# A second expansion by seven products: the first blocks of the last contraction rounded by quarters, and two of its weight sums kept elsewhere

## The chip, the core and the metric

The kernel runs on one core of a Trainium2 chip. The metric is the device time of one execution in microseconds (us), here the median of three runs. The engines named below are TensorE (PE, matmuls; PEld is its weight load), VectorE (DVE), ScalarE (ACT), GpSimd (POOL) and SyncE (SP, which issues the DMAs). SBUF is the ordinary on-chip memory; PSUM, in eight banks of 128 x 512 words, is the memory that TensorE writes.

## The reference

Two transformer blocks run one after the other on 512 tokens of width 1024. The first has neighbourhood attention, a state-space scan and a gated MLP with a convolution. The second has windowed attention and a SwiGLU; the change touches only the SwiGLU:

```python
def swiglu(h, w_in, w_out):                 # h 512 x 1024, w_in 1024 x 5632, w_out 2816 x 1024
    a, b = jnp.split(h @ w_in, 2, axis=-1)
    return (jax.nn.silu(a) * b) @ w_out
...
    h = rmsnorm(x, ffn_norm_pre[i]) * (1.0 + sc2) + sh2
    y = swiglu(h, ffn_w_in[i], ffn_w_out[i])
    x = x + g2 * rmsnorm(y, ffn_norm_post[i])
```

All tensors are float32. The multiplication by `w_in` is called the second expansion, the one by `w_out` the last contraction.

## The kernel before

**Blocks and parts.** Weights come in blocks of 128 x 2048 words (1 MB), numbered through the program; block b lands in `w_raw[b % 2]`. Every float32 operand is split in two rounded parts: the high part is a copy into a rounded type (ScalarE, `w_hi`), the low part is the value minus the high part (`w_lo`), and a product is three matmuls (high by high, high by low, low by high). Outside the second expansion `high` (L281) rounds a whole block in one instruction, and `low` (L290) makes its low part in four instructions of 512 columns on GpSimd, all of which count as one step of the semaphore `lo_done`.

**The second expansion** is blocks 59 to 80, 22 tiles of the hidden layer. Blocks 59 and 60 are multiplied plainly (L297; their gating on VectorE is L2583). The twenty tiles n = 0 to 19 (blocks 61 to 80) are done by a Strassen-like scheme: a tile's 2 x 2 quarters of weights and activations are combined, so that seven products p = 0 to 6 of twelve 128 x 256 matmuls replace eight (`seven`, L1749). Four weight sums are needed, made by VectorE: `sum1` (L2535), `sum2` (L2537), `sum4` (L2544), `sum3` (L2545). They lie in PSUM banks 0, 1, 2 and 3; a copy of quarter 2 (`a21`, made by ScalarE, L2113) lies in bank 7. Each of the seven weight operands ("slots") is rounded by ScalarE (L2107) and gets its low part from GpSimd (slots 0, 2, 6; L1371) or from VectorE (slots 1, 3, 4, 5; L2549). Four sums of activations ("turned sums", L2604 to L2609, 128 x 1024) are split once: ScalarE L2145, low parts of 2 and 0 on GpSimd (L1375), of 1 and 3 on VectorE (L2602).

**Putting products together.** ScalarE copies products 0 and 4 out of PSUM (L2117). VectorE adds: `left_gate` (L2555, after product 2), `third_sum` (L2561, after product 3), `right_gate` (L2566, after product 5), `left_value` (L2570, after product 6). GpSimd adds two more (L1380, L1382). ScalarE applies SiLU (L2121) and VectorE multiplies into the hidden layer (L2577). PE may not start product 5 before `third_sum` of the same tile.

**What sets the order.** Each engine has a list written out by hand, and counting semaphores join them. While PE works on tile n, the others prepare tile n + 1: slot p of tile n + 1 reuses the buffer of slot p of tile n, so ScalarE rounds it when product p of tile n has been used (`half_used`). A turn of VectorE's list is `dve_turn`, of ScalarE's `act_turn`, of GpSimd's `pool_turn`. Block n + 2 is loaded when all low parts of GpSimd of tile n are done.

**The last contraction** is blocks 81 to 91 (`down_rows`, matmuls L356). Its first block needs three things: the hidden tiles split in h_hi (ScalarE, L2158) and h_lo (`hidden_low`, VectorE, L2389), the high part of block 81 (ScalarE, one instruction of 2048 columns, L2161, after product 3 of the last tile), and its low part (GpSimd, L290, behind GpSimd's own additions of the last tile). The products of its second half of tokens also need the last hidden tile.

## Time and profile before

| | |
|---|---|
| median of 3 runs | 1332.73 us (1330.62 to 1333.67) |
| profiled execution | 1336.58 us, its span 1334.8 us, mean granted clock 0.98 |
| PE busy | 1279.5 us (96%) |
| VectorE, ScalarE, GpSimd busy | 706.2 (53%), 625.3 (47%), 604.3 us (45%) |
| the twenty tiles of seven products | from 1003.0 to 1202.3 us |
| the last contraction's matmuls | from 1207.4 us on |

All positions are microseconds from the start of the span. A row of the timeline gives start, duration, engine, line and operation, and in brackets how long the engine had been idle before it and what released it. A duration runs to the end of the pipeline, so rows of one engine can overlap: matmuls of 256 columns start every 0.116 us and show 0.28 us each.

### The profile page before, as it was taken

How to read it: one execution, taken by the hardware profiler on the slowest of the kernel's cores; microseconds unless marked ns; L12 is line 12 of the kernel's file. 1: busy time of each engine (PE TensorE's matmuls, PEld its weight loads, DVE VectorE, ACT ScalarE, POOL GpSimd, SP SyncE). 2: the span in 40 equal slices, each digit the busy share in tenths (PEclk: the TensorE clock that was granted, in tenths of full speed). 3: DMA queues.
4: the chain of work that ended last, by engine and by line, in shares of the span. 5: the costliest groups of instructions: out<-in, count | busy, mean ns of one | idle time of the engine just before them, and what ended most of it. 6: DMA issues, size and time to landing. Idle time of an engine off the chain costs nothing.

```text
span 1334.8 us, 20078 instructions
## 1 busy us (share of the span) xinstructions
PE 1279.5 (96%) x7184; PEld 1061.4 (80%) x7184; DVE 706.2 (53%) x1326; ACT 625.3 (47%) x1113; POOL 604.3 (45%) x516
## 2 busy tenths in 40 slices
PE   8999999999999999999999999999989999998998
PEld 1688888676787888888888778766868999996886
DVE  2576652668436444443532371686368888871113
ACT  3712445686335323322323464687375656552232
POOL 0334243268243544444655824354515555545561
PEclk9999999899898999999999989899999999999999
DMA  9417548041142555555323412110302232332221
GB/s 391 184 67 257 207 149 175 0 149 43 64 165 105 203 189 189 193 194 202 139 93 110 156 64 87 40 49 33 126 1 96 94 123 96 104 116 95 94 95 63
DMA packets 27405, 166.80 MB, mean 125 GB/s; under 512 B 2976, under 2 KB 5280, under 8 KB 8656
## 3 DMA queue, kind: packets, MB, share of 16 engines
q1 hardware_dynamic: 25328, 151.31, 32.6%
q10 hardware_dynamic: 2016, 14.68, 3.0%
q8 instruction: 38, 0.62, 0.2%
q14 instruction: 23, 0.19, 0.0%
HBM read 163.85 MB, written 6.32 MB: 127 GB/s over the span
## 4 chain that ended last, share of the span: by engine, by line
PE 83%; DVE 7%; ACT 4%; DMA 3%; issue 2%; POOL 1%; SPq 0%; ACTq 0%; DVEq 0%; POOLq 0%
PE bank L297 38%; PE bank L1749 14%; PE bank L356 12%; PE bank L333 6%; DMA ada_ring<-ada_dram 2%; DVE ada_ring L2196 1%; PE bank L1441 1%; PE bank L1413 1%; PE bank L569 1%; PE bank L583 1%; PE bank L760 1%; PE bank L555 1%; DVE arena L2261 1%; DMA w_raw<-w_dram 1%; PE bank L736 1%
## 5 line engine op out<-in xcount | busy, mean ns | idle before, releaser
L290 POOL TENSOR_TENSOR w_lo<-w_raw,w_hi 128x512 fp32r<-128x512 f32 x248 | 343.7, 1417 | 463.8 <-ACT w_hi L281 463.8
L297 PE MATMUL bank<-h_hi,w_hi 128*128 128x512 f32 x768 | 305.0, 397 | 7.0 <-DVE h_lo L472 4.3
L297 PE MATMUL bank<-h_lo,w_hi 128*128 128x512 f32 x768 | 302.5, 394 | 0.0
L297 PE MATMUL bank<-h_hi,w_lo 128*128 128x512 f32 x768 | 302.2, 394 | 0.0
L281 ACT ACTIVATE w_hi<-w_raw 128x2048 fp32r<-128x2048 f32 x65 | 124.5, 1915 | 216.4 <-PE bank L297 91.0
L297 PEld LDWEIGHTS bank<-h_hi,w_hi 128*128 128x128 f32 x768 | 146.3, 190 | 38.3 <-issue 7.1
L297 PEld LDWEIGHTS bank<-h_hi,w_lo 128*128 128x128 f32 x768 | 146.3, 190 | 31.0
L297 PEld LDWEIGHTS bank<-h_lo,w_hi 128*128 128x128 f32 x768 | 146.3, 190 | 29.2
L1371 POOL TENSOR_TENSOR w_lo<-w_raw,w_hi 128x512 fp32r<-128x512 f32 x60 | 79.0, 1317 | 102.8 <-ACT w_hi L2107 102.8
L1749 PE MATMUL bank<-arena_rounded,w_hi 128*128 128x256 f32 x640 | 113.3, 278 | 0.2 <-DVE w_lo L2549 0.2
L2389 DVE TENSOR_TENSOR h_lo<-arena,h_hi 128x1024 fp32r<-128x1024 f32 x22 | 31.8, 1455 | 137.1 <-ACT h_hi L1943 129.8
L1749 PEld LDWEIGHTS bank<-arena_rounded,w_hi 128*128 128x128 f32 x640 | 97.4, 189 | 0.6 <-DVE w_lo L2549 0.4
L2215 DVE SCALAR_TENSOR_TENSOR arena<-bank,params,arena 128x511 f32<-128x511 f32 (+1 forms) x36 | 25.4, 704 | 132.9 <-ACT arena L1918 111.4
L1749 PE MATMUL bank<-arena_rounded,w_lo 128*128 128x256 f32 x320 | 88.5, 277 | 0.0
L356 PE MATMUL bank<-w_hi,h_hi 128*128 128x512 f32 x176 | 69.4, 394 | 5.1 <-POOL w_lo L290 5.1
L1749 PE MATMUL bank<-h_hi,w_hi 128*128 128x256 f32 x240 | 67.6, 282 | 2.8 <-DVE ada_ring L2561 2.8
L356 PE MATMUL bank<-w_hi,h_lo 128*128 128x512 f32 x176 | 69.0, 392 | 0.0
L356 PE MATMUL bank<-w_lo,h_hi 128*128 128x512 f32 x176 | 69.0, 392 | 0.0
L1749 PE MATMUL bank<-h_hi,w_lo 128*128 128x256 f32 x240 | 67.6, 282 | 0.0
L1749 PE MATMUL bank<-h_lo,w_hi 128*128 128x256 f32 x240 | 67.2, 280 | 0.0
L2549 DVE TENSOR_TENSOR w_lo<-bank,w_hi 128x512 fp32r<-128x512 f32 x80 | 54.8, 688 | 23.3 <-ACT w_hi L2107 20.0
L2107 ACT ACTIVATE w_hi<-bank 128x512 fp32r<-128x512 f32 x80 | 47.6, 597 | 41.5 <-PE bank L1749 33.9
(315 smaller groups left out, 2545.9 us busy)
## 6 DMA issues: line engine op xcount, KB each, us to landing
w_raw<-w_dram SPq DMA_DIRECT2D x92, 1024.0 KB, 4.8
ada_ring<-ada_dram SPq DMA_DIRECT2D x30, 1024.0 KB, 4.8
ada_ring<-ada_dram ACTq DMA_DIRECT2D x14, 1024.0 KB, 4.9
arena<-ada_dram SPq DMA_DIRECT2D x4, 1024.0 KB, 9.5
arena<-x_dram SPq DMA_DIRECT2D x2, 2048.0 KB, 11.6
bias_copies<-bias_rows SPq DMA_DIRECT2D x1, 4096.0 KB, 17.7
arena<-bias_copies SPq DMA_DIRECT2D x4, 768.0 KB, 5.7
ada_ring<-rpb_dram SPq DMA_DIRECT2D x16, 128.0 KB, 9.2
```

Of the source, the lines that this page charges most:

```text
L281: nc.scalar.activation(w_hi[b % 2][:], w_raw[b % 2][:], ACT.Copy).then_inc(hi_done, 1)
L290: last = nc.gpsimd.tensor_tensor(w_lo[b % 2][:, part], w_raw[b % 2][:, part], w_hi[b % 2][:, part], ALU.subtract)
L297: last = nc.tensor.matmul(bank[:, :], w[:, ft, k, :], x[:, k, :], start=k == first and m == 0, stop=k == final and m == 2)
L333: last = nc.tensor.matmul(ps[f][:, :], w[:, k, f, :], x[:, 2 * gslot + k, :], start=bank_free is not None and k == 0 and m == 0, stop=False)
L356: last = nc.tensor.matmul(ps[2 * t + h][:, :], x[:, slot + k, part], w[n][:, k, cols], start=start and m == 0, stop=stop and m == 2)
L555: last = nc.tensor.matmul(bank[:, 256 * part:256 * part + 256], q1[rows, j, t * 128:(t + 1) * 128], keys, start=True, stop=True)
L1371: nc.gpsimd.tensor_tensor(slot_part[1][p], slot_source(n, p), slot_part[0][p], ALU.subtract).then_inc(lo_done, 1)
L1749: last = nc.tensor.matmul(out, w[:, k], x[:, k], start=k == 0 and m == 0, stop=k == 3 and m == 2)
L2107: nc.scalar.activation(slot_part[0][p], slot_source(n, p), ACT.Copy).then_inc(hi_done, 1)
L2215: link(nc.vector.scalar_tensor_tensor(out=buf[:, 1:n], in0=src[:, 0:n - 1], scalar=w[:, 0, m], in1=buf[:, 1:n], op0=ALU.mult, op1=ALU.add))
L2389: nc.vector.tensor_tensor(h_lo[:, slot:slot + 2, :], HID[:, chunk, :], h_hi[:, slot:slot + 2, :], ALU.subtract)\
L2549: nc.vector.tensor_tensor(slot_part[1][p], slot_source(n, p), slot_part[0][p], ALU.subtract).then_inc(seven_low, 1)
```

## The change

The routines for the seven products are put into functions that take a `Stage` object. Only one stage is made, for the second expansion, so this alone changes no instruction. What changes:

1. **Places of the sums.** `sum4` goes to SBUF (`y_squares`), `sum3` overwrites `a21` in bank 7. Banks 2 and 3 are no longer used for sums, and `sum4` and `sum3` of tile 0 no longer wait for the plain block 60. The next copy of `a21` waits for VectorE's low part of slot 3. `sum4` waits for GpSimd's low part of slot 5.
2. **Who makes low parts.** Slot 5 moves from VectorE to GpSimd in every tile. The low part of turned sum 3 moves from VectorE to GpSimd.
3. **Order on VectorE.** `left_gate` stands ahead of the low part of slot 1.
4. **Blocks 81 and 82 by quarters.** ScalarE rounds each in four instructions of 512 columns, each as soon as the product that used that buffer is done. VectorE makes the low part of block 81, between its other work; GpSimd makes that of block 82.

```diff
-        sum1, sum2, sum4, sum3, a21 = (ps[k][:, :] for k in (0, 1, 2, 3, 7))
+        sum1, sum2, sum3, a21, sum4 = ps[0][:, :], ps[1][:, :], ps[7][:, :], ps[7][:, :], ysq_buf[:, :]
+        BY_POOL, BY_DVE = {0: 1, 2: 2, 5: 3, 6: 4}, {1: 1, 3: 2, 4: 3}
...
+            def pool_turn(st, n, i=0, weigh=True):
+                low_slot(st, n + 1, 0, i)
+                low_slot(st, n + 1, 2, i)
+                if st.conv and weigh:
+                    weighed(st, n - 1, i)
+                more_sums(st, n, i)
+                low_slot(st, n + 1, 5, i)
+                low_slot(st, n + 1, 6, i)
...
+            def last_act_turn(st):
+                b = st.first + SEVENS
+                for p in range(7):
+                    used = st.used + 7 * 19 + p + 1
+                    if p == 0:
+                        snapshot(st, 19, p, st.p1_copy)
+                    if p == 4:
+                        snapshot(st, 19, p, st.p5_copy)
+                    if p == 6:
+                        if st.conv:
+                            center_tap(st, 19)
+                        else:
+                            gate_silu(st, 19)
+                    quarter_high(b + p // 4, p % 4, used)
...
+            def last_sums(st, n, i=0):
+
+                if n:
+                    dve.wait_ge(lo_done, st.low + 4 * (n - 1) + BY_POOL[5] + 8 * i)
+                dve.wait_ge(w_sum, 80 * st.order + 4 * n + 2 + 8 * i)
...
+                def quarter_low(q):
+                    dve.wait_ge(hi_done, high_after(b - 1) + q + 1)
+                    part = slice(512 * q, 512 * q + 512)
+                    return nc.vector.tensor_tensor(w_lo[b % 2][:, part], w_raw[b % 2][:, part], w_hi[b % 2][:, part], ALU.subtract)
+
+                quarter_low(0)
+                third_sum(st, 19)
+                split(0)
+                quarter_low(1)
+                split(1)
+                quarter_low(2)
+                dve.wait_ge(lo_done, low_after(b - 1))
+                quarter_low(3).then_inc(lo_done, 1)
+                right_gate(st, 19)
+                left_value(st, 19)
+                finish(st, 19)
```

How the lists read at three places. First VectorE at the start of the seven products, from the first plain gating to `third_sum` of tile 0; before:

```order
L2583 TENSOR_TENSOR arena<-ada_ring,bank1 128x512 [waits half_used,tap_silu]
L2535 TENSOR_TENSOR bank0<-w_raw1,bank7 128x512 [waits a21_copied]
L2537 TENSOR_TENSOR bank1<-bank0,w_raw1 128x512 [waits w_sum]
L2602 TENSOR_TENSOR arena_rounded<-arena,arena_rounded 128x1024 [waits t_high] x2
L2549 TENSOR_TENSOR w_lo1<-bank1,w_hi1 128x512 [waits hi_done]
L2583 TENSOR_TENSOR arena<-ada_ring,bank3 128x512 [waits half_used,tap_silu]
L2544 TENSOR_TENSOR bank2<-w_raw1,bank1 128x512 [waits tile_free,w_sum]
L2545 TENSOR_TENSOR bank3<-w_raw1,bank7 128x512
L2549 TENSOR_TENSOR w_lo1<-bank3,w_hi1 128x512 [waits hi_done]
L2549 TENSOR_TENSOR w_lo0<-bank0,w_hi0 128x512 [waits hi_done]
L2549 TENSOR_TENSOR w_lo0<-bank2,w_hi0 128x512 [waits hi_done]
```

and now, at the same place (line numbers are those of the changed kernel):

```order
L2299 TENSOR_TENSOR bank1<-bank0,w_raw1 128x512 [waits w_sum]
L2306 TENSOR_TENSOR y_squares<-w_raw1,bank1 128x512 [waits w_sum]
L2307 TENSOR_TENSOR bank7<-w_raw1,bank7 128x512
L2382 TENSOR_TENSOR arena_rounded<-arena,arena_rounded 128x1024 [waits t_high]
L2311 TENSOR_TENSOR w_lo1<-bank1,w_hi1 128x512 [waits hi_done]
L2311 TENSOR_TENSOR w_lo1<-bank7,w_hi1 128x512 [waits hi_done]
L2753 TENSOR_TENSOR arena<-ada_ring,bank3 128x512 [waits half_used,tap_silu]
L2311 TENSOR_TENSOR w_lo0<-bank0,w_hi0 128x512 [waits hi_done]
...
L2306 TENSOR_TENSOR y_squares<-w_raw0,bank1 128x512 [waits w_sum,lo_done]
L2307 TENSOR_TENSOR bank7<-w_raw0,bank7 128x512
L2317 TENSOR_TENSOR ada_ring<-bank5,ada_ring 128x512 [waits seven_snap,half_used]
L2311 TENSOR_TENSOR w_lo1<-bank1,w_hi1 128x512 [waits hi_done]
```

The two last sums of tile 0 now come ahead of the turned sum and of the plain gating, one turned low part is gone, and the sums of tile 1 wait for GpSimd (`lo_done`). Then GpSimd at the same place; before:

```order
L1371 TENSOR_TENSOR w_lo1<-w_raw1,w_hi1 128x512 [waits hi_done]
L1375 TENSOR_TENSOR arena_rounded<-arena,arena_rounded 128x1024 [waits t_high] x2
L1371 TENSOR_TENSOR w_lo1<-w_raw1,w_hi1 128x512 [waits hi_done]
L1371 TENSOR_TENSOR w_lo0<-w_raw1,w_hi0 128x512 [waits hi_done]
L1395 UNCONDITIONAL_BRANCH
```

and now:

```order
L1339 TENSOR_TENSOR w_lo1<-w_raw1,w_hi1 128x512 [waits hi_done]
L1343 TENSOR_TENSOR arena_rounded<-arena,arena_rounded 128x1024 [waits t_high] x2
L1339 TENSOR_TENSOR w_lo1<-w_raw1,w_hi1 128x512 [waits hi_done]
L1343 TENSOR_TENSOR arena_rounded<-arena,arena_rounded 128x1024 [waits t_high]
L1339 TENSOR_TENSOR w_lo0<-y_squares,w_hi0 128x512 [waits hi_done]
L1339 TENSOR_TENSOR w_lo0<-w_raw1,w_hi0 128x512 [waits hi_done]
```

A third turned low part and slot 5 (out of `y_squares`) stand ahead of slot 6. Last, VectorE at the end of the seven products, from the gating of tile 18; before:

```order
L2577 TENSOR_TENSOR arena<-ada_ring 128x512 [waits seven_more,seven_sum,tap_silu]
L2389 TENSOR_TENSOR h_lo<-arena,h_hi 128x1024 [waits g_hi]
L2555 TENSOR_TENSOR ada_ring<-bank5,ada_ring 128x512 [waits seven_snap,half_used]
L2561 TENSOR_TENSOR ada_ring<-bank6,ada_ring 128x256 [waits seven_sum,half_used]
L2389 TENSOR_TENSOR h_lo<-arena,h_hi 128x1024 [waits g_hi]
L2566 TENSOR_TENSOR ada_ring<-bank6,ada_ring 128x256 [waits seven_more,half_used]
```

and now:

```order
L2343 TENSOR_TENSOR arena<-ada_ring 128x512 [waits seven_more,seven_sum,tap_silu]
L2317 TENSOR_TENSOR ada_ring<-bank5,ada_ring 128x512 [waits seven_snap,half_used]
L2396 TENSOR_TENSOR w_lo1<-w_raw1,w_hi1 128x512 [waits hi_done]
L2323 TENSOR_TENSOR ada_ring<-bank6,ada_ring 128x256 [waits seven_sum,half_used]
L2609 TENSOR_TENSOR h_lo<-arena,h_hi 128x1024 [waits g_hi]
L2396 TENSOR_TENSOR w_lo1<-w_raw1,w_hi1 128x512 [waits hi_done]
L2609 TENSOR_TENSOR h_lo<-arena,h_hi 128x1024 [waits g_hi]
L2396 TENSOR_TENSOR w_lo1<-w_raw1,w_hi1 128x512 [waits hi_done]
L2396 TENSOR_TENSOR w_lo1<-w_raw1,w_hi1 128x512 [waits hi_done,lo_done]
L2328 TENSOR_TENSOR ada_ring<-bank6,ada_ring 128x256 [waits seven_more,half_used]
```

Four low parts of block 81 stand between the additions, and both splits of hidden tiles come after `left_gate` of the last tile.

## Rows read from the trace of the kernel before

**Rows 1.** Stages (by windows): time, busy of PE, PEld, DVE, ACT, POOL (instructions); granted clock; DMA.
```profile
1050.00:1100.00 50.00, 50.00 (x433) 50.00 (x432) 42.26 (x68) 29.48 (x56) 26.64 (x26) 1.00 0.32 111
1240.00:1335.00 95.00, 89.35 (x392) 73.06 (x390) 22.15 (x31) 28.14 (x36) 40.56 (x28) 0.99 0.24 89
```

**Rows 2.** Waits of PE over the span: waiting, releasing line, total us, times, longest.
```profile
PE bank L356 <- POOL w_lo L290: 5.1, 1, 5.1
...
PE bank L1749 <- DVE ada_ring L2561: 2.8, 1, 2.8
```

**Rows 3.** Timeline of PE, start of the seven products.
```profile
1003.02 0.28 PE L1749 MATMUL bank<-h_hi,w_hi 128*128 128x256 f32 x1
...
1007.75 0.50 PE L1749 MATMUL bank<-arena_rounded,w_hi 128*128 128x256 f32 x2 [0.24 <-DVE w_lo L2549]
1013.86 0.36 PE L1749 MATMUL bank<-h_hi,w_hi 128*128 128x256 f32 x1 [2.81 <-DVE ada_ring L2561]
```

**Rows 4.** Timeline of VectorE, start, and one steady turn of tiles 1 and 2.
```profile
996.96 6.78 DVE L2602 TENSOR_TENSOR arena_rounded<-arena,arena_rounded 128x1024 fp32r<-128x1024 f32 x2
...
1005.04 0.70 DVE L2544 TENSOR_TENSOR bank<-w_raw,bank 128x512 f32<-128x512 f32 x1
...
1013.29 0.42 DVE L2561 TENSOR_TENSOR ada_ring<-bank,ada_ring 128x256 f32<-128x256 f32 x1
...
1017.29 0.69 DVE L2535 TENSOR_TENSOR bank<-w_raw,bank 128x512 f32<-128x512 f32 x1
...
1018.74 0.69 DVE L2544 TENSOR_TENSOR bank<-w_raw,bank 128x512 f32<-128x512 f32 x1
...
1027.05 0.69 DVE L2535 TENSOR_TENSOR bank<-w_raw,bank 128x512 f32<-128x512 f32 x1
```

**Rows 5.** Timeline of ScalarE in the same stretch.
```profile
994.84 3.89 ACT L2145 ACTIVATE arena_rounded<-arena 128x1024 fp32r<-128x1024 f32 x4
...
1006.37 1.57 ACT L2107 ACTIVATE w_hi<-bank 128x512 fp32r<-128x512 f32 x3 [6.15 <-DVE bank L2545]
...
1015.57 0.60 ACT L2107 ACTIVATE w_hi<-bank 128x512 fp32r<-128x512 f32 x1 [1.94 <-PE bank L1749]
```

**Rows 6.** Timeline of GpSimd in the same stretch.
```profile
996.91 5.75 POOL L1375 TENSOR_TENSOR arena_rounded<-arena,arena_rounded 128x1024 fp32r<-128x1024 f32 x2 [2.52 <-ACT arena_rounded L2145]
...
1017.80 1.30 POOL L1371 TENSOR_TENSOR w_lo<-w_raw,w_hi 128x512 fp32r<-128x512 f32 x1 [2.69 <-ACT w_hi L2107]
```

**Rows 7.** The turned low parts by source line: ns min/median/max, starts.
```profile
L2602 DVE TENSOR_TENSOR arena_rounded<-arena,arena_rounded x2: 3410/3428/3445, 997.0 to 1000.3; 128x1024 fp32r<-128x1024 f32 x2
L1375 POOL TENSOR_TENSOR arena_rounded<-arena,arena_rounded x2: 2415/2895/3375, 996.9 to 999.3; 128x1024 fp32r<-128x1024 f32 x2
```

**Rows 8.** Timeline around the end of the seven products, all engines.
```profile
1198.23 1.92 ACT L2161 ACTIVATE w_hi<-w_raw 128x2048 fp32r<-128x2048 f32 x1 [1.90 <-PE bank L1749]
...
1198.57 1.21 DVE L2389 TENSOR_TENSOR h_lo<-arena,h_hi 128x1024 fp32r<-128x1024 f32 x1
...
1200.49 0.74 POOL L1380 TENSOR_TENSOR ada_ring<-ada_ring 128x256 f32<-128x256 f32 x1 [5.46 <-ACT ada_ring L2117]
...
1201.88 6.62 POOL L290 TENSOR_TENSOR w_lo<-w_raw,w_hi 128x512 fp32r<-128x512 f32 x5
...
1202.07 0.28 PE L1749 MATMUL bank<-arena_rounded,w_lo 128*128 128x256 f32 x1
1207.41 0.77 PE L356 MATMUL bank<-w_hi,h_hi 128*128 128x512 f32 x1 [5.06 <-POOL w_lo L290]
```

**Rows 9.** Windows around three idle stretches of PE, columns as in rows 1.
```profile
852.00:854.00 2.00, 0.37 (x4) 0.13 (x2) 1.28 (x2) 1.07 (x3) 0.00 (x0) 1.00 0.01 4
...
855.20:858.60 3.40, 3.13 (x12) 1.41 (x11) 2.71 (x11) 3.06 (x13) 2.29 (x4) 0.51 0.00 0
...
1013.00:1014.00 1.00, 0.14 (x1) 0.17 (x2) 0.90 (x3) 0.63 (x2) 1.00 (x2) 1.00 1.01 426
...
1207.00:1210.00 3.00, 2.59 (x6) 2.14 (x7) 0.00 (x0) 0.00 (x0) 3.00 (x4) 0.50 0.49 137
```

More of the change, by code:

```diff
@@ L35 @@
 B_QKV, B_O, B_UP2, B_DOWN2, B_END = 49, 55, 59, 81, 92
-SEVEN0, SEVENS = B_UP2 + 2, 20
+SEVENS, FIRSTS = 20, (B_UP2 + 2,)
+QUARTERED = tuple(b + SEVENS + k for b in FIRSTS for k in range(2))
 def sevens_before(b):
-    return min(max(b - SEVEN0, 0), SEVENS)
+    return sum(min(max(b - first, 0), SEVENS) for first in FIRSTS)
 def used_after(b):
@@ new lines, in pool_sevens @@
+            def pool_sevens(st):
+                low_slot(st, 0, 0)
+                low_turned(st, 2)
+                low_turned(st, 0)
+                low_slot(st, 0, 2)
+                low_turned(st, 3)
+                low_slot(st, 0, 5)
+                low_slot(st, 0, 6)
+                pool_turn(st, 0, weigh=False)
+                pool_turn(st, 1)
+                with pool.Fori(0, 8) as i:
+                    pool_turn(st, 2, i)
+                    pool_turn(st, 3, i)
+                pool_turn(st, 18)
+                if st.conv:
+                    weighed(st, 18)
+                more_sums(st, 19)
+                b = st.first + SEVENS + 1
+                for q in range(4):
+                    if q == 3 and st.conv:
+                        weighed(st, 19)
+                    pool.wait_ge(hi_done, high_after(b - 1) + q + 1)
+                    if q == 3:
+                        pool.wait_ge(lo_done, low_after(b - 1))
+                    part = slice(512 * q, 512 * q + 512)
+                    last = nc.gpsimd.tensor_tensor(w_lo[b % 2][:, part], w_raw[b % 2][:, part], w_hi[b % 2][:, part], ALU.subtract)
+                last.then_inc(lo_done, 1)
@@ new lines, in turned_highs, with act_sevens @@
+            def turned_highs(st, ks):
+                for k in ks:
+                    t = TURNED[k]
+                    act.wait_ge(t_sum, 4 * st.order + max(k, t) + 1)
+                    nc.scalar.activation(t_parts[t][0], st.h_sums[:, t], ACT.Copy).then_inc(t_high, 1)
+            def act_sevens(st, plain):
+                act.wait_ge(aff_done, 32 if not st.conv else 16)
+                copy_a21(st, 0)
+                high_slot(st, 0, 0)
+                plain(0)
+                turned_highs(st, range(4))
+                for p in (1, 2, 3):
+                    high_slot(st, 0, p)
+                plain(1)
+                for p in (4, 5, 6):
+                    high_slot(st, 0, p)
+                copy_a21(st, 1)
+                act_turn(st, 0, silu=False)
+                act_turn(st, 1)
+                with act.Fori(0, 8) as i:
+                    act_turn(st, 2, i)
+                    act_turn(st, 3, i)
+                act_turn(st, 18, copy=False)
+                last_act_turn(st)
@@ new lines, in last_sums, with low_slot @@
+            def last_sums(st, n, i=0):
+                if n:
+                    dve.wait_ge(lo_done, st.low + 4 * (n - 1) + BY_POOL[5] + 8 * i)
+                dve.wait_ge(w_sum, 80 * st.order + 4 * n + 2 + 8 * i)
+                nc.vector.tensor_tensor(sum4, st.raw(n, 1), sum2, ALU.subtract).then_inc(w_sum, 1)
+                nc.vector.tensor_tensor(sum3, st.raw(n, 0), a21, ALU.subtract).then_inc(w_sum, 1)
+            def low_slot(st, n, p, i=0):
+                dve.wait_ge(hi_done, st.high + 7 * n + p + 1 + 14 * i)
+                nc.vector.tensor_tensor(st.part[1][p], st.source(n, p), st.part[0][p], ALU.subtract).then_inc(seven_low, 1)
@@ new lines, in finish, with dve_turn @@
+            def finish(st, n, i=0):
+                if st.conv:
+                    outer(st, n)
+                else:
+                    gated_sums(st, n, i)
+            def dve_turn(st, n, i=0):
+                if n:
+                    left_value(st, n - 1, i)
+                first_sums(st, n + 1, i)
+                last_sums(st, n + 1, i)
+                if n:
+                    finish(st, n - 1, i)
+                left_gate(st, n, i)
+                low_slot(st, n + 1, 1, i)
+                third_sum(st, n, i)
+                low_slot(st, n + 1, 3, i)
+                low_slot(st, n + 1, 4, i)
+                right_gate(st, n, i)
@@ new lines, in dve_sevens @@
+            def dve_sevens(st, plain, split, turns):
+                turned_sums(st)
+                plain(0)
+                first_sums(st, 0)
+                last_sums(st, 0)
+                dve.wait_ge(t_high, 4 * st.order + 1)
+                nc.vector.tensor_tensor(t_parts[1][1], st.h_sums[:, 1], t_parts[1][0], ALU.subtract).then_inc(seven_low, 1)
+                low_slot(st, 0, 1)
+                low_slot(st, 0, 3)
+                plain(1)
+                low_slot(st, 0, 4)
+                turns()
+                left_value(st, 18)
+                finish(st, 18)
+                left_gate(st, 19)
+                b = st.first + SEVENS
+                def quarter_low(q):
+                    dve.wait_ge(hi_done, high_after(b - 1) + q + 1)
+                    part = slice(512 * q, 512 * q + 512)
+                    return nc.vector.tensor_tensor(w_lo[b % 2][:, part], w_raw[b % 2][:, part], w_hi[b % 2][:, part], ALU.subtract)
[10 more added lines that the diff above has]
+                finish(st, 19)
```

470 lines of the change are left out of this document (223 added, 247 removed).

## The prediction

> **What bounds the kernel now.** I read first the windows by stage [rows 1]: in the middle of the seven products PE is busy for all of 50.00 us, VectorE for 42.26 and GpSimd for 26.64, and in the last contraction PE is busy for 89.35 of 95 us, the rest being the ending. So PE's own work sets the time here, and only what leaves PE idle can be won or lost. Next I read PE's waits [rows 2]. In the part that the change touches two matter: 5.1 us ahead of the last contraction, for GpSimd's low part of block 81, and 2.8 us in tile 0, for `third_sum`. The steady tiles have none. One tile takes 9.76 us (the first sum starts at 1017.29 and again at 1027.05 [rows 4]), 1.39 us a product.
>
> **The wait in tile 0.** Seven products start at 1003.02, product 5 at 1013.86 [rows 3]; five products at 1.39 would have it at 1010.0, so about 3.9 us are lost (0.24 and 2.81 are shown as idle; the rest is that a matmul's row lasts longer than its turn). It waited for `third_sum`, which runs at 1013.29 for 0.42 us [rows 4], plus 0.15 until PE starts. Going back: VectorE spends 6.78 us from 996.96 on two turned low parts and reaches the last sums of tile 0 at 1005.04 [rows 4], behind the plain block whose banks they use; ScalarE is idle 6.15 us for them [rows 5].
>
> Why 6.78 us, when another low part of 128 x 1024 takes 1.21 [rows 8]? GpSimd ran its two at the same time, in 5.75 us [rows 6]. Singly [rows 7]: GpSimd's first took 2.42 us, its second 3.38; VectorE's took 3.41 and 3.45. The first of GpSimd is the free one; VectorE's first began 0.05 us behind it and ended about 1 us after it; GpSimd's second lost that 1 us; VectorE's second ended about 1 us after that. So two such instructions, both with all operands in SBUF, do not run side by side: each waits for the other's instruction in flight, in turns. The Trainium skill ("SBUF — State Buffer", section "Who interferes with whom") says that whichever of VectorE and GpSimd has the shared port pair holds it for the whole instruction and the other fully blocks, also for a `tensor_tensor` with both inputs in SBUF. By that rule the trace agrees: 3.41 is 2.42 + 1.0. I use this below in both places.
>
> The new chain, from the same rows. VectorE: two sums take 1.45 us (1017.29 to 1018.74 [rows 4]), and the first two of tile 0 still end at 996.96, where the turned low parts began; the two last ones, 1.3 more with their semaphore, leave it free at 998.4. Its one turned low part waits for GpSimd's first (996.91 + 2.42 = 999.3) and ends at 1000.4. Slots 1 and 3 follow until 1001.7, 0.6 to 0.7 each; their high parts are there, since ScalarE is done with the turned sums at 998.7 [rows 5]. The plain gating waits for block 60, whose last matmul stands ahead of 1003.02 [rows 3], and ends at 1003.9, slot 4 at 1004.6, the first two sums of tile 1 at 1007.0. GpSimd: its second turned low part 1002.7, slot 2 at 1004.0 (1.30 each [rows 6]), third turned low part 1006.4, slot 5 at 1007.7. For that slot the sums of tile 1 now wait. So: 1007.8, two sums to 1009.1, `left_gate` 1009.7, slot 1 at 1010.4 (its high part, 0.6 on ScalarE behind `sum4`, is done at 1009.3), `third_sum` 1010.85, PE at 1011.0. Gain 13.86 - 11.0 = **2.8 us**. The bound above: PE loses nothing, 3.9. Below: GpSimd's queue slips by the 2.4 us of one more turned low part, 0.4. I take 2.8, since every duration in it has a row. What is late next is GpSimd's slot 5, then the two sums.
>
> **The steady tiles, at nothing.** VectorE loses one low part a tile (0.6 us), which nobody waited for. GpSimd gains one (1.30): four and two additions of 0.74 are 6.7 of 9.76 us. Place: ScalarE rounds slot 5 from 1015.57 to 1016.2 [rows 5], GpSimd stands idle until 1017.80 [rows 6], the new one fits from 1016.25 to 1017.55. So slot 6 is not moved, nor the load behind it. `sum4` runs at 1018.74 [rows 4]: 1.2 us after the low part that it now waits for. The other new wait (copy of `a21` for slot 3) is met a product earlier. `left_gate` ahead of slot 1 swaps two instructions of 0.6 that both precede `third_sum`. Where `sum4` and `sum3` lie costs nothing: each still reads one operand from PSUM. If the 0.25 us ahead of slot 6 is overrun, the load has to be later by more than ScalarE's copy of `a21` waits before anything shows.
>
> **The end.** PE's last matmul of tile 19 starts at 1202.07, the contraction's first at 1207.41 [rows 8]: 5.2 us lost. GpSimd started the low part at 1201.88, after its additions at 1200.49, and needs about 5.3 us for four quarters. Now VectorE does it, by quarters. Tile 19 begins at 1202.2 - 9.76 = 1192.4, so its products 0 to 3 end at 1193.8, 1195.2, 1196.6 and 1198.0, and the four high parts follow them by about a microsecond. VectorE's list in the old time: `left_gate`, after product 2, until 1197.5, quarter 0 until 1198.1, `third_sum` until 1198.6 (as before, where the split follows at 1198.57), split 0 until 1199.8, quarter 1 until 1200.4. Here GpSimd comes in: ScalarE's copy of product 4 no longer stands behind a 1.92 us instruction [rows 8], so its additions begin at 1200.1. With turns as above: addition to 1201.1, split 1 to 1202.3, addition to 1203.0, quarter 2 to 1203.6, GpSimd's first quarter of block 82 to 1204.9, quarter 3 to 1205.5, PE at 1205.6. Gain **1.8 us**. If VectorE never waited, 1200.4 + 1.2 + 0.6 + 0.6 gives 1202.8, PE at 1203.0: gain 4.4. If VectorE waited for one more GpSimd quarter (1.3), 0.5. I take 1.8. `right_gate`, SiLU and the last gating come after quarter 3, until about 1207.2; they are needed for the second token half of block 81, 24 matmuls of 0.23 us (89.35 by 392 [rows 1]) after PE's start, at 1211. GpSimd ends block 82 at about 1210, needed 48 matmuls after PE's start, at 1216.5. Blocks 83 on move with PE.
>
> **The clock.** After the 5.06 us idle PE ran six matmuls at granted 0.50 (1.2 GHz) [rows 9], 2.59 us that at 2.4 GHz would be 1.3. After the 2.81 us idle in tile 0 the granted clock stayed 1.00, but after a stretch near 853 with PE busy for 0.37 of 2 us it was about 0.50 for over 3 us [rows 9]. So a gap of the expected 3.4 us may or may not lower it, and I count nothing; if it stays up, 1.3 more. The Trainium skill ("TensorE: Matmul & The Clock Gate", section "HAM oscillation — how this bites in real kernels") puts the harmful idle gap at over about 3.4 us; by that the 2.81 us agrees, the stretch at 853 does not, and the sum would be 1.3 larger or not, on the edge.
>
> **Sum.** 2.8 + 1.8 = 4.6 us off the profiled 1336.58 us (span 1334.8 and 1.8 around it): 1332.0. The median of the runs stands 3.85 lower, 1332.73, so 1332.73 - 4.6 = **1328.1 us**, 0.35% faster.
>
> **Rivals.**
> A. Turns at both places, as above: 1328.1; with 0.5 to 1.3 either way 1326.7 to 1330. For it: four durations in rows 7 that only turns explain. Chance 0.56.
> B. VectorE is held up less at the end, or the clock stays up: gain at the end 3.1 (1.8 + 1.3) to 5.7 (4.4 + 1.3), total 5.9 to 8.5: 1326.8 to 1324.2. For it: block 82 may land late, so that GpSimd's quarter comes after quarter 3 (1.3 us less). Against: GpSimd's two additions come in any case. Chance 0.26.
> C. One of the two waits stays: GpSimd's longer list makes `third_sum` as late as before, or VectorE's end list ends at 1207. Gain 1.8 to 2.8 or less: 1330 to 1332.5. Against: it needs 2 us that no row has. Chance 0.13.
> D. Slower: GpSimd becomes the pace of the steady tiles. Its slot 5 is now ahead of `sum4`, of the high part of slot 1 and in the end of product 1. It decides from the point where that low part ends later than 1018.74 in the tile of rows 4, 1.2 us later than worked out; then each us is paid in 18 tiles. Half a microsecond over would be 9 us, less the 4.6: 1337. Against: GpSimd is idle 2.69 us at just this place [rows 6] and 3 us of every tile remain. Chance 0.05.
>
> **How the numbers follow.** A change under 0.2% (2.7 us) can't be told from none here: faster means below 1330.07. A gives faster in nine of ten (0.50), B always (0.26), C in a third (0.04): 0.80. Same: the rest of A and of C, 0.15. Slower 0.05. The range reaches from inside B (1324.5) to C (1331.5), leaving out part of C, of B's end, and D.
>
> **What would show it.** Right: PE's wait in tile 0 falls to 1 us or less and its releaser is still `third_sum`; VectorE's turned low part lasts over 2 us; VectorE's split 1 and quarters 2 and 3 last visibly longer than 1.2 and 0.6 us, each with a GpSimd instruction in flight; PE's idle ahead of the contraction is about 3.3 us, released by VectorE. Steady tiles at 9.76 us. Wrong: an idle below 1.5 us at the end (then VectorE did not take turns), a GpSimd low part of slot 5 as releaser of `sum4` in the steady tiles, or tiles longer than 9.8 us.

## The result and the profile after

| | before | changed |
|---|---|---|
| median of 11 runs each, one chip | 1333.67 us (1330.62 to 1336.51) | 1327.47 us (1322.36 to 1329.14) |
| ratio, with its 95% interval | | 0.9949 [0.9936, 0.9963] |
| profiled execution, its span | 1336.58, 1334.8 us | 1324.79, 1323.0 us |
| VectorE, GpSimd busy | 706.2, 604.3 us | 693.1, 631.4 us |

The changed kernel is 0.51% faster, 6.8 us by the ratio (6.2 us by the medians); 1328.1 us was predicted, 4.6 us less than before. The two profiled executions differ by 11.8 us. Where these lie:

| stretch (from the PE timelines) | before | changed | predicted gain | gain |
|---|---|---|---|---|
| first matmul of the seven products to product 5 of tile 0 | 10.84 | 7.53 | 2.8 | 3.3 |
| from there to the last matmul of tile 19 | 188.22 | 188.21 | 0 | 0.0 |
| last matmul of tile 19 to the first of the last contraction | 5.34 | 2.94 | 1.8 | 2.4 |
| first to last matmul of the last contraction | 121.55 | 120.17 | 0 (1.3 if the clock stays up) | 1.4 |
| the four together | | | 4.6 | 7.1 |
| start of the span to the first matmul of the seven products | 1003.02 | 998.33 | 0 | 4.7 |

The last row is not counted as the change's: the medians give 6.2 us and the ratio 6.8, which the 7.1 us of the four stretches fill by themselves, and the experiments below, which share the part ahead of the seven products with the changed kernel, begin them anywhere from 999.1 to 1001.7 us. In this pair of profiles the granted clock was down less often there in the execution of the changed kernel (a mean of 0.72 and 0.76 in the windows from 136 to 142 and from 337 to 344 us before, 1.00 in both after).

The waits of PE that answer to [rows 2] (releasing line, total us, times, longest):

```profile
PE bank L356 <- DVE w_lo L2396: 2.7, 1, 2.7
PE bank L1629 <- DVE ada_ring L2323: 0.4, 1, 0.4
```

5.1 us have become 2.7, released by VectorE instead of GpSimd, and 2.8 have become 0.4, with the same releaser, `third_sum`. The timeline of PE at the places of [rows 3] and at the end of [rows 8] (start, us, engine, line, operation, in brackets the idle time before and its releaser):

```profile
998.33 0.28 PE L1629 MATMUL bank<-h_hi,w_hi 128*128 128x256 f32 x1
...
1005.85 0.36 PE L1629 MATMUL bank<-h_hi,w_hi 128*128 128x256 f32 x1 [0.39 <-DVE ada_ring L2323]
...
1194.07 0.28 PE L1629 MATMUL bank<-arena_rounded,w_lo 128*128 128x256 f32 x1
1197.00 0.47 PE L356 MATMUL bank<-w_hi,h_hi 128*128 128x512 f32 x1 [2.66 <-DVE w_lo L2396]
```

VectorE at the start, against [rows 4]:

```profile
992.40 0.69 DVE L2306 TENSOR_TENSOR y_squares<-w_raw,bank 128x512 f32<-128x512 f32 x1
...
993.60 2.12 DVE L2382 TENSOR_TENSOR arena_rounded<-arena,arena_rounded 128x1024 fp32r<-128x1024 f32 x1
...
1002.89 0.69 DVE L2306 TENSOR_TENSOR y_squares<-w_raw,bank 128x512 f32<-128x512 f32 x1 [0.71 <-POOL w_lo L1339]
...
1004.10 0.68 DVE L2317 TENSOR_TENSOR ada_ring<-bank,ada_ring 128x512 f32<-128x512 f32 x1
1004.70 0.68 DVE L2311 TENSOR_TENSOR w_lo<-bank,w_hi 128x512 fp32r<-128x512 f32 x1
1005.29 0.41 DVE L2323 TENSOR_TENSOR ada_ring<-bank,ada_ring 128x256 f32<-128x256 f32 x1
```

and GpSimd, against [rows 6]:

```profile
992.22 5.76 POOL L1343 TENSOR_TENSOR arena_rounded<-arena,arena_rounded 128x1024 fp32r<-128x1024 f32 x2 [2.52 <-ACT arena_rounded L1940]
...
999.20 2.41 POOL L1343 TENSOR_TENSOR arena_rounded<-arena,arena_rounded 128x1024 fp32r<-128x1024 f32 x1
1001.57 1.29 POOL L1339 TENSOR_TENSOR w_lo<-y_squares,w_hi 128x512 fp32r<-128x512 f32 x1
```

`sum4` of tile 0 (L2306) now runs at 992.40, 5.9 us ahead of PE's first product, where before it ran 2.0 us behind it. VectorE's turned low part lasts 2.12 us where the free one takes 1.21 [rows 8]: it waited for GpSimd's. The sums of tile 1 wait 0.71 us for GpSimd's slot 5 (L1339, ends at 1002.86), then come two sums, `left_gate`, slot 1 and `third_sum`: the chain of the prediction.

The end, against [rows 8]. VectorE:

```profile
1191.69 0.69 DVE L2396 TENSOR_TENSOR w_lo<-w_raw,w_hi 128x512 fp32r<-128x512 f32 x1
1192.29 1.76 DVE L2609 TENSOR_TENSOR h_lo<-arena,h_hi 128x1024 fp32r<-128x1024 f32 x1
1193.98 2.88 DVE L2396 TENSOR_TENSOR w_lo<-w_raw,w_hi 128x512 fp32r<-128x512 f32 x2
```

and GpSimd in the same time:

```profile
1192.04 0.94 POOL L1348 TENSOR_TENSOR ada_ring<-ada_ring 128x256 f32<-128x256 f32 x1 [5.02 <-ACT ada_ring L1873]
1192.94 1.71 POOL L1350 TENSOR_TENSOR ada_ring<-ada_ring 128x256 f32<-128x256 f32 x1
1194.61 3.40 POOL L1394 TENSOR_TENSOR w_lo<-w_raw,w_hi 128x512 fp32r<-128x512 f32 x2
```

Quarters 2 and 3 (L2396, x2) take 2.88 us where two free ones take 1.3; split 1 takes 1.76 instead of 1.21; GpSimd's second addition takes 1.71 instead of 0.74. Both engines look fully busy between PE's end and start, and VectorE spends about half of its 4.6 us from split 1 on waiting for GpSimd. The windows there show PE idle, and then the clock (time; busy of PE, PEld, DVE, ACT, POOL; granted clock; DMA share; GB/s):

```profile
1196.00:1197.00 1.00, 0.00 (x0) 0.03 (x1) 1.00 (x2) 0.00 (x0) 1.00 (x2) 1.00 0.00 0
...
1197.00:1200.00 3.00, 3.00 (x13) 2.52 (x14) 1.21 (x3) 1.67 (x3) 2.55 (x3) 1.00 0.63 186
```

In [rows 9] the window of 3 us, of which PE worked 2.59, held six matmuls at granted 0.50; here thirteen at 1.00 (2.4 GHz).

### The profile page after: what moved, and what is told of

Read it like the earlier page. It is cut to its first block, busy times and chain, and to the rows that moved or that the text cites. A ratio compares the mean times of both kernels' runs of the same rounds, so it can differ in the third digit from the quotient of the medians.

```text
span 1323.0 us, 20093 instructions
## 1 busy us (share of the span) xinstructions
PE 1273.6 (96%) x7184; PEld 1057.2 (80%) x7184; DVE 693.1 (52%) x1309; ACT 626.9 (47%) x1119; POOL 631.4 (48%) x533
## 4 chain that ended last, share of the span: by engine, by line
PE 84%; DVE 6%; ACT 3%; DMA 3%; POOL 2%; issue 2%; SPq 0%; DVEq 0%; ACTq 0%
PE bank L297 39%; PE bank L1629 14%; PE bank L356 12%; PE bank L333 6%; DMA ada_ring<-ada_dram 2%; PE bank L1486 1%; DVE ada_ring L2416 1%; PE bank L1458 1%; PE bank L580 1%; PE bank L594 1%; PE bank L566 1%; DMA w_raw<-w_dram 1%; DVE arena L2481 1%; PE bank L771 1%; PE bank L747 1%
## 5 line engine op out<-in xcount | busy, mean ns | idle before, releaser
L290 POOL TENSOR_TENSOR w_lo<-w_raw,w_hi 128x512 fp32r<-128x512 f32 x240 | 336.1, 1432 | 457.3 <-ACT w_hi L281 457.3
L1339 POOL TENSOR_TENSOR w_lo<-w_raw,w_hi 128x512 fp32r<-128x512 f32 x60 | 78.1, 1304 | 69.0 <-ACT w_hi L1858 67.5
L2426 DVE CUSTOM_DVE_ANT_0 ada_ring<-ada_ring,arena 128x1024 f32<-128x1024 f32 x48 | 62.3, 1335 | 0.0
L1629 PEld LDWEIGHTS bank<-arena_rounded,w_lo 128*128 128x128 f32 x320 | 60.1, 188 | 0.0
```

The lines of the kernel that those rows point to most:

```text
L290: last = nc.gpsimd.tensor_tensor(w_lo[b % 2][:, part], w_raw[b % 2][:, part], w_hi[b % 2][:, part], ALU.subtract)
L1339: nc.gpsimd.tensor_tensor(st.part[1][p], st.source(n, p), st.part[0][p], ALU.subtract).then_inc(lo_done, 1)
L1629: last = nc.tensor.matmul(product_at[p], w[:, k], x[:, k], start=k == 0 and m == 0, stop=k == 3 and m == 2)
L2426: last = nc.vector.tensor_tensor_reduce(out=src, in0=src, in1=row2, scale=1.0, scalar=0.0, op0=ALU.mult, op1=ALU.add, accum_out=dots[:, 2 ...
```

## The experiments

My theory: three separate gains, each with its own cause. At the start the two last sums of tile 0 made early; at the end VectorE's quarters, held up by turns with GpSimd; and a clock that no longer falls behind a shorter gap. Each kernel below is the changed one with one edit. Lengths are read from the timeline of PE: "start" is the first matmul of the seven products to product 5 of tile 0, "sevens" its first to its last matmul, "gap" the idle step ahead of the contraction, "contraction" its first to its last matmul.

| kernel | start | sevens | gap | contraction | time: median, ratio to before |
|---|---|---|---|---|---|
| before | 10.84 | 199.06 | 5.34 | 121.55 | |
| changed | 7.53 | 195.74 | 2.94 | 120.17 | 1327.47, 0.9949 [0.9936, 0.9963] |
| 1 end undone | 7.52 | 195.73 | 5.32 | 121.58 | 1331.04, 0.9987 [0.9978, 0.9996] |
| 2 early sums undone | 9.49 | 199.22 | 2.94 | 120.21 | 1330.58, one run |
| 3 GpSimd kept away | 7.52 | 195.73 | 0.80 | 120.18 | 1326.28, one run |
| 4 copies in PSUM | 7.52 | 195.73 | 0.79 | 120.18 | 1324.77, one run |
| 5 turned low part back | 7.72 | 195.93 | 2.94 | 120.18 | 1326.75, one run |
| 6 an improved version | 7.11 | 195.66 | 0.11 | 120.10 | 1324.20, 0.9934 [0.9919, 0.9949] |
| 7 changed, again | 7.51 | 195.72 | 2.94 | 120.18 | 1325.66, 0.9951 [0.9937, 0.9966] |
| 8 start undone | 10.43 | 198.64 | 2.94 | 120.18 | 1329.10, 0.9974 [0.9961, 0.9986] |
| 9 slot 5 back on VectorE | 8.34 | 196.56 | 2.94 | 121.81 | 1328.18, one run |

Ratios are to the kernel before on the same chip, whose medians there were 1333.67 (changed), 1333.62 (1 to 4), 1332.65 (5 to 8) and 1333.22 us (9).

**1. The end undone.** Block 81 is rounded whole by ScalarE and gets its low part from GpSimd, as before.

```diff
-QUARTERED = tuple(b + SEVENS + k for b in FIRSTS for k in range(2))
+QUARTERED = ()
...
-                last_act_turn(st)
+                ...
+                nc.scalar.activation(w_hi[1][:], w_raw[1][:], ACT.Copy).then_inc(hi_done, 1)
...
-                quarter_low(0)
                 third_sum(st, 19)
-                split(0)
-                quarter_low(1)
                 split(1)
-                quarter_low(2)
-                dve.wait_ge(lo_done, low_after(b - 1))
-                quarter_low(3).then_inc(lo_done, 1)
```

> The changed kernel with the end of the seven products put back: blocks 81 and 82 rounded whole by ScalarE, both low parts by GpSimd; the start as changed. My theory: the two gains are separate, so from the first matmul of the seven products to product 5 of tile 0 stays near 7.5 us (before 10.84, changed 7.52), PE's loss ahead of the contraction goes back to about 5.3 us (changed 2.93) released by GpSimd, and after it the granted clock is about 0.5 for some microseconds, so that the contraction's matmuls take about 121.5 us from first to last start (changed 120.2). Time: 3.3 us under the kernel before, ratio 0.9975. Rival: the change of the start alone carries the gain and the quarters only shift a wait; then this kernel's ratio is near 0.995 like the changed kernel's.

```profile
PE bank L356 <- POOL w_lo L290: 5.0, 1, 5.0
```

The gap is back at 5.32 us with its old releaser, and the contraction is 1.4 us longer, its first 3 us at granted 0.52. The start stays as short as in the changed kernel. The end is worth 2.4 + 1.4 = 3.8 us by the traces. By the times the rest (the start alone) gives 0.9987, 1.7 us with 0.5 to 2.9 in the interval (the two medians differ by 2.6), where the trace gives 3.3: the expected ratio of 0.9975 lies just outside the interval, on the fast side, and the rival's 0.995 (all gain from the start) far outside.

**2. Only the early sums undone.** `sum4` and `sum3` of tile 0 come behind the plain gating again; the turned low part 3 stays on GpSimd.

```diff
                 first_sums(st, 0)
-                last_sums(st, 0)
...
                 low_slot(st, 0, 1)
-                low_slot(st, 0, 3)
                 plain(1)
+                dve.wait_ge(tile_free, F_UP2 + 4)
+                last_sums(st, 0)
+                low_slot(st, 0, 3)
                 low_slot(st, 0, 4)
```

> The changed kernel with sum4 and sum3 of tile 0 made late again, behind the second plain gating; they stay in SBUF and bank 7, and GpSimd keeps turned low part 3. My theory: the early sums are what the start gains by. Then ScalarE is idle some microseconds for them again, GpSimd's low part of slot 5 comes about 1.5 us later, and product 5 of tile 0 starts about 9.6 us after the first matmul of the seven products (changed 7.52, before 10.84). Rival: the gain comes from taking turned low part 3 off VectorE; then it stays near 7.5.

Product 5 starts at 9.49 us, 2.0 later than in the changed kernel, again released by `third_sum`:

```profile
1009.93 0.55 PE L1629 MATMUL bank<-h_hi,w_hi 128*128 128x256 f32 x1 [2.36 <-DVE ada_ring L2323]
```

One of the four edits at the start thus carries 2.0 of its 3.3 us. Here the clock fell behind the gap, which makes the seven products 1.5 us longer than the 2.0 alone:

```profile
1010.00:1013.00 3.00, 3.00 (x14) 3.00 (x15) 1.11 (x3) 0.12 (x2) 1.53 (x3) 0.50 0.45 186
```

**3. GpSimd kept away from VectorE at the end.** Its additions of tile 19 and its low part of block 82 wait until block 81 is done.

```diff
-                more_sums(st, 19)
                 b = st.first + SEVENS + 1
+                pool.wait_ge(lo_done, low_after(b - 1))
+                more_sums(st, 19)
                 for q in range(4):
```

> The changed kernel, but GpSimd's two additions of tile 19 and its low part of block 82 wait until VectorE is done with block 81. Theory of turns (two instructions with all operands in SBUF exclude each other): VectorE's second split takes 1.2 us instead of 1.76 and its quarters 2 and 3 1.3 together instead of 2.88, so the contraction starts about 2.1 us sooner, 0.8 us after the last matmul of the seven products (changed 2.93). Rival (VectorE's instructions are slow there for another reason, such as the loads or PE): durations and 2.93 stay. GpSimd's later list should cost nothing: the last hidden tile is wanted 5.5 us after the contraction's start.

```profile
1195.61 1.22 DVE L2608 TENSOR_TENSOR h_lo<-arena,h_hi 128x1024 fp32r<-128x1024 f32 x1
1196.75 1.29 DVE L2395 TENSOR_TENSOR w_lo<-w_raw,w_hi 128x512 fp32r<-128x512 f32 x2
1198.96 0.42 DVE L2327 TENSOR_TENSOR ada_ring<-bank,ada_ring 128x256 f32<-128x256 f32 x1 [0.92 <-POOL ada_ring L1348]
```

Split 1 falls from 1.76 to 1.22 us and the two quarters from 2.88 to 1.29, and the gap from 2.94 to 0.80, as expected to the digit. So 2.1 of the 2.9 us that remain after the change come from GpSimd's work beside VectorE's. Whether it is the SBUF inputs is asked next. GpSimd's additions are late now and `right_gate` waits 0.92 us for them, which PE does not feel: the contraction has its 120.18 us.

**4. GpSimd beside VectorE again, another operand.** GpSimd's list is that of the changed kernel, but ScalarE copies quarters 2 and 3 of block 81 into PSUM and VectorE subtracts from the copies.

```diff
+                    if p in (2, 3):
+                        nc.scalar.activation(ps[p][:, :], w_raw[b % 2][:, 512 * p:512 * p + 512], ACT.Copy).then_inc(a21_copied, 1)
...
+                    if q >= 2:
+                        dve.wait_ge(a21_copied, SEVENS * (st.order + 1) + q - 1)
+                    source = ps[q][:, :] if q >= 2 else w_raw[b % 2][:, part]
-                    return nc.vector.tensor_tensor(w_lo[b % 2][:, part], w_raw[b % 2][:, part], w_hi[b % 2][:, part], ALU.subtract)
+                    return nc.vector.tensor_tensor(w_lo[b % 2][:, part], source, w_hi[b % 2][:, part], ALU.subtract)
```

> The changed kernel, but ScalarE copies quarters 2 and 3 of block 81 to the free PSUM banks 2 and 3, and VectorE's low parts of these two read the copy: one operand in PSUM, one in SBUF, the same two instructions, GpSimd beside them as in the changed kernel. Theory: only instructions with both inputs in SBUF take turns with GpSimd; then these two take 1.3 us together instead of 2.88, and the contraction starts 1.3 to 1.6 us after the last matmul of the seven products (changed 2.93), while split 1 still takes about 1.76. Rival: any VectorE instruction that touches SBUF takes turns with GpSimd; then 2.88 and 2.93 stay.

VectorE first, then GpSimd:

```profile
1194.30 1.22 DVE L2614 TENSOR_TENSOR h_lo<-arena,h_hi 128x1024 fp32r<-128x1024 f32 x1
1195.44 1.28 DVE L2401 TENSOR_TENSOR w_lo<-bank,w_hi 128x512 fp32r<-128x512 f32 x2
```

```profile
1194.45 1.67 POOL L1348 TENSOR_TENSOR ada_ring<-ada_ring 128x256 f32<-128x256 f32 x1 [5.42 <-ACT ada_ring L1873]
1196.08 0.73 POOL L1350 TENSOR_TENSOR ada_ring<-ada_ring 128x256 f32<-128x256 f32 x1
```

The quarters take 1.28 us for two with GpSimd's additions beside them, the second of which takes its free 0.73 (0.74 in [rows 8]). In the changed kernel their neighbours were the second addition and a quarter of block 82; here they are the end of the first addition and the second. So it is the pair of SBUF inputs, not nearness in time, that makes them wait. The expected gap of 1.3 to 1.6 us, with split 1 still at 1.76, was missed: 0.79 and 1.22. Of the gain of 2.15 us, 1.6 is the quarters. The other 0.5 is an order that the edit changed by the way: ScalarE's copies pushed its copy of product 4, and with it GpSimd's first addition, behind the start of split 1 (by 0.15 us; in the changed kernel the addition was 0.25 ahead), so that GpSimd waited (1.67 us) and split 1 did not.

**5. Only the turned low part 3 back on VectorE.**

```diff
                 nc.vector.tensor_tensor(t_parts[1][1], st.h_sums[:, 1], t_parts[1][0], ALU.subtract).then_inc(seven_low, 1)
+                dve.wait_ge(t_high, 4 * st.order + 4)
+                nc.vector.tensor_tensor(t_parts[3][1], st.h_sums[:, 3], t_parts[3][0], ALU.subtract).then_inc(t_low, 1)
...
                 low_slot(st, 0, 2)
-                low_turned(st, 3)
                 low_slot(st, 0, 5)
```

> The changed kernel with only turned low part 3 back on VectorE; sum4 and sum3 stay early. Theory of turns: VectorE now has two such instructions beside GpSimd's two, so they last over 3 us each in part again and the slots follow some 1.5 to 3 us later, but GpSimd's slot 5 comes 1.3 to 2.4 us earlier; product 5 of tile 0 starts 7.5 to 8.3 us after the first matmul, at most 0.8 later than in the changed kernel (7.52). Rival (no turns): VectorE does it in 1.2 us within idle time and GpSimd's slot 5 is 2.4 us earlier; then product 5 starts at about 7.0, with nothing lost.

```profile
995.11 2.12 DVE L2381 TENSOR_TENSOR arena_rounded<-arena,arena_rounded 128x1024 fp32r<-128x1024 f32 x1
997.16 3.41 DVE L2383 TENSOR_TENSOR arena_rounded<-arena,arena_rounded 128x1024 fp32r<-128x1024 f32 x1
```

It costs 3.4 us on VectorE and only 0.2 at PE (7.72 against 7.53). GpSimd loses its 2.4 us from the same chain and VectorE has slack until block 60 is done: with the sums early, this move is worth next to nothing.

**6. An improved version.** Experiment 3, and with it: quarter 0 and split 0 ahead of `left_gate` of tile 19, ScalarE's h_hi one product earlier, and in tile 0 `third_sum` ahead of slot 1.

```diff
+                if isinstance(i, int) and n == 0:
+                    third_sum(st, n, i)
+                    low_slot(st, n + 1, 1, i)
...
-                left_gate(st, 19)
                 b = st.first + SEVENS
...
                 quarter_low(0)
-                third_sum(st, 19)
                 split(0)
+                left_gate(st, 19)
                 quarter_low(1)
+                third_sum(st, 19)
                 split(1)
...
-                    if p in (1, 2):
-                        two = slice(2 * p - 2, 2 * p)
+                    if p in (0, 1):
+                        two = slice(2 * p, 2 * p + 2)
```

> The changed kernel with three edits meant to win the rest: GpSimd keeps away from its last additions and block 82 until VectorE is done with block 81; quarter 0 and split 0 stand ahead of left_gate of tile 19, in time in which VectorE is idle, with ScalarE's two high parts of hidden tiles one product earlier; third_sum of tile 0 stands ahead of the low part of slot 1. My theory: product 5 of tile 0 at 7.0 us (changed 7.52), and block 81 ready before PE's last matmul of the seven products, so the contraction starts 0.2 us after it (changed 2.93). 3.2 us under the changed kernel, ratio 0.9925. Rival: what PE gains there comes back later, since block 82 and 83 are made and loaded no earlier; then the contraction's matmuls take longer than 120.2 us from first to last.

The gap is 0.11 us and the contraction does not give it back. The start is 0.42 us shorter, but the sevens as a whole only 0.08: in tile 1 product 5 is late instead. Two things stand in the chain ahead of it, a load, seen on ScalarE, and a turn, seen on VectorE's gating:

```profile
1011.89 0.60 ACT L1864 ACTIVATE bank<-w_raw 128x512 f32<-128x512 f32 x1 [1.18 <-DMA w_raw<-w_dram]
```

```profile
1015.26 1.48 DVE L2342 TENSOR_TENSOR arena<-ada_ring 128x512 f32<-128x512 f32 x1
```

In the changed kernel the same copy waited 0.74 us, and it starts 10.7 us after the first product in both: PE runs earlier by 0.4, the load of block 63 does not. The gating, which takes 0.69 us alone, loses 0.8 us to GpSimd (whose low part runs from 1014.89 to 1016.20), as it does in the changed kernel. No experiment takes the load or this turn away alone, so which of them would give back the 0.34 us is not shown. The time is 1324.20 us, ratio 0.9934 [0.9919, 0.9949], against 0.9951 [0.9937, 0.9966] of the changed kernel on the same chip. It is faster than the kernel before. The expected ratio of 0.9925 lies inside the interval. Against the changed kernel its trace is 2.97 us shorter in the three stages (195.66 + 0.11 + 120.10 against 195.72 + 2.94 + 120.18), and the medians differ by 1.5; the intervals overlap, so the times alone don't prove it.

**7. The changed kernel once more**, beside 6:

> The changed kernel once more, unedited, on the same chip and beside the same runs of the kernel before as the two kernels that follow. All theories: 7.5 us to product 5 of tile 0, 195.7 us for the seven products, 2.9 us ahead of the contraction, ratio 0.995. What its profile is to show is the granted clock after the 2.9 us: it stayed at 1.0 in the first profile, and I do not know whether it always does.

All three stages repeat within 0.02 us, and the clock stayed up behind the 2.94 us gap again.

**8. The whole start undone, the end as changed.** Experiments 2 and 5 in one kernel; its diff is theirs.

> The changed kernel with its start undone: sum4 and sum3 of tile 0 late, turned low part 3 back on VectorE; places of the sums, slot 5 on GpSimd and the quarters at the end stay. My theory: product 5 of tile 0 starts 10.6 us after the first matmul of the seven products (before 10.84), the end stays at 2.9 us; ratio 0.9975 if the clock stays up, a gain of about 3.8 us at the end and next to none at the start. Rival: the start is won by the sums alone; then it is 9.5 us, as in the kernel with only the sums late.

```profile
993.12 3.45 DVE L2380 TENSOR_TENSOR arena_rounded<-arena,arena_rounded 128x1024 fp32r<-128x1024 f32 x1
996.49 3.41 DVE L2382 TENSOR_TENSOR arena_rounded<-arena,arena_rounded 128x1024 fp32r<-128x1024 f32 x1
...
1001.13 0.69 DVE L2305 TENSOR_TENSOR y_squares<-w_raw,bank 128x512 f32<-128x512 f32 x1
```

The start is 10.43 us, 2.9 of the 3.3 back; the 0.4 us that stay belong to slot 5 on GpSimd and the new place of `left_gate`, which no experiment tells apart here. PE was idle for 2.46 us ahead of product 5, and the granted clock stayed at 1.00:

```profile
1009.60 0.36 PE L1628 MATMUL bank<-h_hi,w_hi 128*128 128x256 f32 x1 [2.46 <-DVE ada_ring L2322]
```

By the traces the end alone gives 3.8 us, by the times 0.9974, 3.5 us (1.9 to 5.2): they agree. Together with experiments 2 and 5: undoing the sums costs 2.0 us alone and 2.7 where the turned part is undone too (10.43 against 7.72); undoing the turned part costs 0.2 alone and 0.9 where the sums are late (10.43 against 9.49). The two edits aren't additive, but in either order the sums carry most.

**9. Slot 5 back on VectorE**, `sum4` still in SBUF.

```diff
-        BY_POOL, BY_DVE = {0: 1, 2: 2, 5: 3, 6: 4}, {1: 1, 3: 2, 4: 3}
+        BY_POOL, BY_DVE = {0: 1, 2: 2, 6: 3}, {1: 1, 3: 2, 4: 3, 5: 4}
...
                 low_slot(st, n + 1, 4, i)
                 right_gate(st, n, i)
+                low_slot(st, n + 1, 5, i)
```

> The changed kernel with the low part of slot 5 back on VectorE in every tile; sum4 stays in SBUF, so this instruction now has both inputs in SBUF. Question: what did moving slot 5 to GpSimd bring? Theory of turns: at the start VectorE's slot 5 of tile 0 falls on GpSimd's third turned low part and waits for its end, about 1.3 us; the sums of tile 1 come later and product 5 of tile 0 starts 8.2 us after the first matmul (changed 7.52, before 10.84). In the steady tiles it runs while GpSimd is idle, so a tile stays at 9.76 us. Rival 1: slot 5 on GpSimd is itself what holds VectorE up at the start (0.71 us of idle ahead of sum4 of tile 1 in the changed kernel); then product 5 starts at 7.0 or less. Rival 2: VectorE has no room for it in the steady tiles beside the rest; then tiles get longer than 9.8 us.

The start is 0.8 us longer, since the low part of slot 5 now has both inputs in SBUF on VectorE and stands behind GpSimd's third turned part:

```profile
1000.64 2.31 DVE L2307 TENSOR_TENSOR w_lo<-y_squares,w_hi 128x512 fp32r<-128x512 f32 x1
```

In the steady tiles it takes its free 0.69 us and a tile 9.76 us: there the edit is worth nothing in either direction, as it was costed. The gap ahead of the contraction is 2.94 us as in the changed kernel, but here the clock fell, not in the gap but about 1 us after PE had started again (its first matmul's row lasts 0.47 us, as in the changed kernel, the one at 1199.67 lasts 0.63), and the contraction is 1.6 us longer:

```profile
1198.64 0.47 PE L356 MATMUL bank<-w_hi,h_hi 128*128 128x512 f32 x1 [2.67 <-DVE w_lo L2394]
...
1199.67 0.63 PE L356 MATMUL bank<-w_hi,h_lo 128*128 128x512 f32 x1
```

```profile
1198.70:1201.70 3.00, 3.00 (x9) 2.42 (x10) 1.15 (x3) 1.67 (x3) 2.56 (x3) 0.65 0.70 202
```

## Why the prediction was right, and where its sizes were off

- **What bounds the kernel.** Only PE's two waits could be won. Right: outside of them the sevens are equal to 0.01 us. The third gain, the clock, hangs on the second wait.
- **The start, 2.8 predicted, 3.3 measured.** The chain is the predicted one, each link a little early. From PE's first product: GpSimd's slot 5 done at 4.53 us (4.7 predicted, each of its instructions a few hundredths shorter), `sum4` at 4.56 (4.8), `left_gate` at 5.77 (6.1), `third_sum` at 6.96 (7.4), PE at 7.52 (8.0). I had added the rows' durations, and instructions of one engine start 0.60 us apart where a row says 0.69. That is 0.5 us of 3.3 over six links. What the prediction did not single out is that the early sums carry most of it: 2.0 of the 3.3 us by experiment 2, 2.7 by experiments 5 and 8.
- **Turns, the mechanism of the sum.** Right at both places. VectorE's turned part lasted 2.12 us (2.0 worked out), and at the end quarters 2 and 3 took 2.88. Experiments 3 and 4 settle it: taking GpSimd away, or one SBUF input, gives the free 1.28 us.
- **The end, 1.8 predicted, 2.4 measured.** Same chain again, 3.5 us from PE's last matmul to its next predicted, 2.94 measured (3.3 and 2.66 as idle time). Counted back from PE's last matmul of tile 19 at 1194.07, which answers to 1202.07, GpSimd's first addition begins at 1200.04 (1200.1), split 1 ends at 1202.05 (1202.3), the second addition at 1202.65 (1203.0), PE starts at 1205.0 (1205.6). The turns follow in the predicted order, but each is 0.05 to 0.2 us shorter than the row's duration that I took for it: the five from the first addition's end to quarter 3's end took 3.9 us, 4.4 predicted. It is the same error as at the start.
- **The clock, counted as 0, 1.4 measured.** The mis-sized term. The prediction counted nothing for it, though it said "if it stays up, 1.3 more", and it did. It is no certain gain: the same 2.94 us gap left it up in the changed kernel, its repeat and experiments 2, 5 and 8, and let it fall in experiment 9. The Trainium skill ("TensorE: Matmul & The Clock Gate", section "HAM oscillation — how this bites in real kernels") puts the harmful gap at over about 3.4 us; the 5.06 us before agree with it, but experiment 9 (2.67 us idle) and experiment 2 (2.36 us idle, clock at 0.50 behind it) speak against that figure as a bound.
- **The steady tiles, at nothing.** Right: 9.76 us a tile. GpSimd's slot 5 at 1018.09 ends 1.1 us ahead of `sum4` at 1020.49, and the load is not moved. What the prediction did not see is that the turns are there too, before and after: VectorE's gating (L2577, now L2343; both inputs in SBUF) takes 1.25 us at the median and 0.69 at the least, since GpSimd's slot 6 is in flight. So 0.56 us of VectorE's busy time in each steady tile is waiting; PE does not feel it.
- **Rivals.** The turns of A happened at both places, and the median of 1327.47 us lies in A's range of 1326.7 to 1330. But A's gain is at most 6.0 us, and the gain is 7.1 by the traces. By its own words it was B that came true: the clock stayed up, the end gave 2.4 + 1.4 = 3.8 us (3.1 to 5.7 predicted) and the whole 7.1 (5.9 to 8.5). B's other way, fewer turns, did not occur. C (one wait stays) and D (GpSimd sets the pace) did not occur.
- **The sum.** 7.1 us by the four stretches, 6.8 by the ratio, 4.6 predicted: 0.5 at the start, 0.6 at the end and 1.4 of clock are the difference. That 1328.1 is only 0.6 us from 1327.47 is in part luck: the kernel before had 1333.67 us over 11 runs where the forecast started from 1332.73 over 3, and that 0.9 us hides part of a gain that was forecast too small.

**Still open.** The parts measured by time alone are 1.7 us for the start and 3.5 for the end, 5.2 together, where the whole gives 6.8 and the traces 3.3 + 3.8. The intervals (0.5 to 2.9, 1.9 to 5.2, 4.9 to 8.5) cover all but the start alone. The clock falls at other places of the program too, partly other ones each time, and the runs don't say whether experiment 1 had more of it. The new place of `left_gate` was never undone alone.

## What to carry to other kernels

Before giving one engine work to relieve another, look at where both read their operands: VectorE's `tensor_tensor` with two SBUF inputs beside a GpSimd instruction costs up to GpSimd's instruction per turn (1.3 for two quarters became 2.9). Where such a pair stands at the end of a wait that counts, hold GpSimd back until VectorE is through, or put one operand into PSUM; here either took the gap from 2.94 to 0.8 us (0.5 of it, with the PSUM copies, by an order that they changed). And of several edits that shorten one chain, ask which of them makes the first late thing early: of four at the start, making two sums early gave at least 2.0 of 3.3 us.
